# Gate rows of a residual join by broadcast loads, normalization of the next layer's input on ScalarE, and a new order of layer 0

## The chip, the cores and the metric

The kernel runs on all 8 cores of one Trainium2 chip; every core runs the same program on its own share of the data. A core has five engines with an instruction stream each: TensorE (PE), VectorE (DVE), ScalarE (ACT), GpSimd (POOL) and SyncE (SP). POOL and SP also issue the DMAs of this kernel. An engine carries out its own stream in order and waits on semaphores for the others. The metric is device time in microseconds of the slowest core. Nothing is exchanged between cores.

## What is computed

The reference is a two-layer diffusion backbone over 1536 tokens a core, 1024 wide. Layer 0 mixes with gated linear recurrences (4 HGRN2 heads of 128 and 4 GLA heads of 64), layer 1 with retention (8 heads). Around each mixer stands the same frame:

```
h_c = rms_norm(x_c, norm_w[l]) * (1.0 + sc_c) + sh_c
out_c = even_mixer(h_c, ...)        # layer 0; odd_mixer in layer 1
x_c = x_c + g_c * out_c
```

`sc`, `sh` and `g` come from the conditioning, `SiLU(cond) @ ada_w[l] + ada_b[l]`, one row of each for a segment of 256 tokens. What matters here is the join between the two layers: the output projection of layer 0, the product with the gate row `g`, the sum with x, the mean of squares over 1024 columns and its root, the normalization of layer 1's input, its turn from token rows into feature rows, and scale and shift on the way out of PSUM.

## The kernel before

The 1536 tokens are 12 blocks of 128 rows or three thirds (q = 0, 1, 2) of 512. Layer 0 goes over six head groups p, for each third and each direction of the scan. What every engine does in layer 0 and in the join is written out in a table of short names, `ORDER`, one list for each of PE, ACT, DVE and POOL, and carried out as it stands. PE's results go to eight PSUM banks in turn: an entry of PE's list waits until the entry eight places before it has been taken out of its bank.

The names that matter (digits follow them: for J and Y the block in hexadecimal, for H the third and one of 8 feature chunks):

- `J b hf`: one half (512 columns) of the output projection of block b. PE does 8 matmuls (`out_block0`, L758 in the profile), DVE multiplies the bank with the broadcast gate row `gbc0` (`gated_out`, L1558).
- `Y b`: DVE adds the old x (`residual`, L1567), ACT takes square sum, logarithm and root (`norm1`, L1010 to L1014).
- `N b`: normalization of the block, a multiply with the root by row (`normed1`, L1431, on DVE). `Y` and `N` are to be told apart: one ends at the root, the other uses it.
- `H q kc`: turn of four blocks' 128 columns (`features1`, 4 matmuls with the identity, L594), then scale and shift out of the bank: `modulate1`, L1047 on ACT and L1437 on DVE, 12 of each.
- `m l cg`: a piece of the conditioning product. `m 0 4` and `m 0 5` give the gate of layer 0, 6 rows (segments) of 1024 (`grow`); DVE adds the bias (L1462).
- `n c hf`: the gate rows. PE multiplies a column of the identity, spread over 128 columns, with `grow` in float32 (`gate_row`, L744), so that all 128 partitions hold the row of one chunk of segments, c = 0 for blocks 0 to 7 and c = 1 for blocks 8 to 11; ACT copies the bank to `gbc0` (L1063).
- `X`, `M` (last part L1495), `K` (chain of four, L1528), `S` (mask, L1536), `O` (gated output, L1545): the scan work of layer 0 on DVE. `R` is its group norm: PE L741, ACT L1162 and L1164, POOL L1885. `T` is a turn of keys.

The join takes the blocks in the order 8, 9, a, b, 0, ..., 7. Eight evictions or more of q = 2 and q = 0 can be made before block 7 is done, those of q = 1 only after it. Layer 1 then runs head by head; its first unit waits for the features of q = 0, its second for q = 1.

SP's list (`sync_program`) is written by hand. In the last group of layer 0 it stores states, loads x of the first four blocks (`x_in`, L2020, after DVE's last `M`), loads constants (L2087), four small states (L2039), cos and sin (L2091, L2092), stores the last states, and then alternates: store x of a block after the residual (L2025), load x of the block four places on once that store has landed and the block's buffer is read. POOL issues the weight loads: `Q1` is the second half of w_o (L1791), `w0` and `w1` the first two weights of layer 1 (L1890).

In layer 1 the kernel already fetches its gate rows by a store of `grow` to DRAM and two broadcast loads (`gates1`, L2045 and L2050).

Of the kernel before, what the change touches and what calls it, by code (L numbers as in the profile page):

```python
# [93 lines left out]
def gate0(n, q, d):  # L94
# [9 lines left out]
        h22 h26 h25 h20 h00 h27 h02 h21 h23 h04 h24 h07 h03 h05 h01 h06 a02 v05 b00 v00 v04 a00 q00 g020 b02 h15 h14 h16 h13 h12 h17 h10 h11 g100 b10 q01 b01  # L104
        a01 v01 q02 l42 l40 T000 a10 b11 g000 T001 v03 S0010 m10 v10 v02 g110 l41 T011 S0000 b12 S0110 g010 K001 T021 K011 a11 q11 T010 K000 a12 K010 S0100
        q10 K021 q12 S0210 S0200 m11 T020 O000 O010 a21 R000 a20 R010 K020 q21 b21 v15 S1100 T111 S1110 T100 S1000 O020 v11 g120 a22 T101 K111 b22 b20 T110
        g200 T120 K100 K110 S1210 v14 v13 R020 S1010 S1200 K120 g210 T121 K101 q22 q20 O110 v12 O100 K121 m12 g220 a31 T211 T210 b31 a30 S2110 S2000 T200 v21
        O120 S2100 R110 K200 K210 T201 v20 K211 R100 g320 b30 v25 S2010 T220 a32 K201 b32 T221 S2210 q30 m13 K220 R120 y40 K221 S2200 O210 O200 q31 g410 q32
        g300 S3000 g310 T300 z41 v24 O220 v23 k40 T311 S3110 R210 z40 S3010 R200 K311 T301 k41 q40 S3100 T310 y42 g420 K300 v22 S3200 g400 K310 T321 K301 y41
        q42 z42 T320 R220 K321 k42 O310 q41 S3210 K320 O300 v34 T400 v35 y50 S4001 O320 v30 z50 k50 v31 S4111 T411 S4000 y52 g421 S4110 K400 S4010 v32 T421  # L110
        S4011 k52 K411 T420 K421 z52 v33 T401 z51 R300 S4210 q50 S4211 K420 R320 y51 S4201 T410 q52 K401 g401 R310 S4200 K410 q51 S4101 S4100 O421 g411 g521
        O420 O411 g511 T520 S5200 O410 S5201 O401 k51 m04 R420 R411 K520 S5210 T521 O400 g500 S5211 g510 g520 K521 T511 g501 S5001 S5110 S5111 O521 O520 R421
        m05 R521 S5010 T501 S5100 R410 K511 S5000 R520 n11 T500 n10 R401 T510 K500 S5101 K501 S5011 n01 K510 J81 R400 J80 J91 O500 J90 R500 O501 Ja1 O511 O510
        Ja0 R501 Jb1 Jb0 n00 J01 J00 J10 R511 J11 R510 J20 J21 H23 J31 H25 J30 J41 J40 J50 J51 H20 J60 H01 H24 H26 H07 H00 J61 J70 J71 H22 H03 H06 H27 H21 H04
        H02 H05 H17 H16 H13 H15 H12 H10 H11 H14
# [2147 lines left out]
```

## Time and profile before

| | us |
|---|---|
| median of 3 runs (lowest, highest) | 673.26 (673.13, 675.22) |
| the profiled execution | 674.5 |
| its span on the slowest core (core 1) | 673.0 |
| spans of all cores | 667.6 to 673.0 |
| busy on core 1: PE, ACT, DVE, POOL | 600.0, 478.7, 446.7, 244.2 |

Layer 0 lies between about 60 and 320 us, the join between 317 and 380, layer 1 from 380 to about 620, and the last projection and norm behind it. All times are from the start of the span of core 1, unless another core is named. The 40 slices of the page are 16.8 us each. A mean of an instruction is its duration; where instructions of an engine follow each other without a gap, the next begins 0.06 to 0.15 us before the end of the one before, so that start to start is a little less.

### The profile page before, as it was taken

How to read it: one execution, taken by the hardware profiler on the slowest of the kernel's cores; microseconds unless marked ns; L12 is line 12 of the kernel's file. 1: busy time of each engine (PE TensorE's matmuls, PEld its weight loads, DVE VectorE, ACT ScalarE, POOL GpSimd, SP SyncE). 2: the span in 40 equal slices, each digit the busy share in tenths (PEclk: the TensorE clock that was granted, in tenths of full speed). 3: DMA queues.
4: the chain of work that ended last, by engine and by line, in shares of the span. 5: the costliest groups of instructions: out<-in, count | busy, mean ns of one | idle time of the engine just before them, and what ended most of it. 6: DMA issues, size and time to landing. Idle time of an engine off the chain costs nothing.

```text
span 673.0 us, 14183 instructions; the slowest of 8 cores (667.6 to 673.0 us)
## 1 busy us (share of the span) xinstructions
PE 600.0 (89%) x4528; PEld 358.1 (53%) x4528; DVE 446.7 (66%) x777; ACT 478.7 (71%) x842; POOL 244.2 (36%) x302
## 2 busy tenths in 40 slices
PE   0019999999999899999999699999999999997994
PEld 0017565666655576554544457464755646454442
DVE  0304658879998898886589924564756557476776
ACT  1607999998889889885475725766767566575685
POOL 6000134466765534546320003233141323304374
PEclk9999999999999999996999899999999999998898
DMA  7999335055643620539978564231534217227344
GB/s 204 208 170 229 62 63 111 18 119 103 120 92 69 107 57 2 121 79 192 277 252 227 114 108 79 56 81 34 122 60 107 48 57 142 59 76 230 130 168 177
DMA packets 41796, 79.56 MB, mean 118 GB/s; under 512 B 3534, under 2 KB 28778, under 8 KB 38908
## 3 DMA queue, kind: packets, MB, share of 16 engines
q0 software_dynamic: 7408, 40.16, 32.5%
q1 hardware_dynamic: 34316, 38.50, 18.1%
q8 instruction: 38, 0.62, 0.4%
q14 instruction: 34, 0.28, 0.1%
HBM read 90.47 MB, written 22.04 MB: 167 GB/s over the span
## 4 chain that ended last, share of the span: by engine, by line
PE 69%; ACT 10%; DMA 8%; DVE 6%; issue 5%; POOL 1%; DVEq 0%; ACTq 0%; another core or an unknown queue 0%; POOLq 0%; SPq 0%
PE P L622 19%; DMA mem<-ada_w 7%; PE P L804 6%; PE P L758 4%; PE S L622 3%; PE O L622 3%; PE Y L758 2%; PE O L898 2%; PE X L622 2%; PE X L758 2%; PE S L876 2%; PE Y L864 1%; DMA mem<-x 1%; PE O L901 1%; PE X L638 1%
## 5 line engine op out<-in xcount | busy, mean ns | idle before, releaser
L622 PE MATMUL P<-hT,mem 128*128 128x512 bf16 x736 | 170.8, 379 | 3.5 <-ACT mem L1214 2.0
L622 PEld LDWEIGHTS P<-hT,mem 128*128 128x128 bf16 x736 | 70.3, 98 | 81.9 <-issue 7.1
L1915 POOL TENSOR_TENSOR mem<-mem 128x512 bf16<-128x512 f32 x24 | 27.8, 1156 | 140.8 <-ACT mem L1253 134.4
L1812 POOL TENSOR_TENSOR xe<-mem,zero 128x8 f32<-128x8 f32 x36 | 11.2, 321 | 116.0 <-DVE mem L1473 115.9
L1473 DVE TENSOR_TENSOR_SCAN mem<-consts_sb,mem 128x516 f32<-128x516 f32 x36 | 49.9, 1387 | 4.1 <-DVE mem L1471 0.5
L1635 DVE TENSOR_TENSOR mem<-P,mem 128x512 bf16<-128x512 f32 x32 | 21.8, 683 | 38.0 <-PE P L622 38.0
L804 PE MATMUL P<-mem,hT 128*128 128x256 bf16 x384 | 45.3, 273 | 0.2 <-DVE mem L1638 0.2
L622 PE MATMUL S<-hT,mem 128*128 128x512 bf16 x176 | 40.8, 379 | 0.0
L1657 DVE TENSOR_TENSOR mem<-S,mem 128x512 bf16<-128x512 f32 x48 | 32.7, 684 | 11.6 <-PE S L876 11.4
L804 PEld LDWEIGHTS P<-mem,hT 128*128 128x128 bf16 x384 | 37.5, 98 | 5.3 <-issue 0.7
L1885 POOL TENSOR_TENSOR ogT<-ogT,mem 128x512 bf16<-128x512 bf16 x24 | 29.6, 1235 | 27.9 <-ACT mem L1164 23.0
L1649 DVE TENSOR_TENSOR mem<-X,mem 128x512 bf16<-128x512 f32 x32 | 22.1, 691 | 23.1 <-PE X L827 22.9
L576 PE MATMUL O<-scondT,mem 128*128 128x6 bf16 x160 | 5.0, 172 | 33.5 <-DMA mem<-ada_w 33.5
L758 PE MATMUL P<-mem,ogT 128*128 128x512 bf16 x144 | 34.8, 391 | 0.0
L1868 POOL TENSOR_TENSOR mem<-mem 128x512 bf16<-128x512 f32 x24 | 26.5, 1108 | 22.6 <-DVE mem L1528 22.5
L1906 POOL TENSOR_TENSOR mem<-mem 128x1024 bf16<-128x1024 bf16 x16 | 34.0, 2147 | 0.1
L622 PE MATMUL O<-hT,mem 128*128 128x512 bf16 x144 | 33.7, 379 | 0.2 <-ACT mem L1079 0.2
L1690 DVE SCALAR_TENSOR_TENSOR ogT<-O,colsA,mem 128x512 bf16<-128x512 f32 x24 | 18.0, 750 | 21.4 <-POOL mem L1915 21.4
L1229 ACT ACTIVATE mem<-Y,wtok 128x512 bf16<-128x512 f32 x32 | 20.2, 683 | 16.7 <-PE Y L844 16.7
L1494 DVE SCALAR_TENSOR_TENSOR mem<-mem 128x512 bf16<-128x512 f32 x36 | 26.6, 738 | 6.7 <-ACT mem L1127 2.9
L1243 ACT ACTIVATE mem<-O 128x512 bf16<-128x512 f32 x24 | 14.2, 591 | 22.9 <-PE S L912 16.2
L1206 ACT CAST mem<-P 128x512 bf16<-128x512 f32 x24 | 14.1, 586 | 20.4 <-PE P L804 20.4
(398 smaller groups left out, 1525.4 us busy)
## 6 DMA issues: line engine op xcount, KB each, us to landing
mem<-ada_w POOLq DMA_DIRECT2D x12, 1024.0 KB, 12.7
y<-mem SPq DMA_DIRECT2D x14, 512.0 KB, 4.2
mem<-x POOLq DMA_DIRECT2D x3, 2048.0 KB, 20.3
mem<-w_h POOLq DMA_DIRECT2D x6, 1024.0 KB, 11.0
mem<-x SPq DMA_DIRECT2D x12, 512.0 KB, 5.9
mem<-w_h POOLq DMA_DIRECT2D x8, 768.0 KB, 8.6
mem<-w_v POOLq DMA_DIRECT2D x8, 512.0 KB, 8.5
mem<-w_o POOLq DMA_DIRECT2D x4, 1024.0 KB, 12.7
```

Source lines behind the costliest of these rows:

```text
L622: mm = eng.matmul(bank[:, :], lhsT=W[:, kc, c0:c0 + 128], rhs=hT[:, kc, tok0:tok0 + 512], start=kc == 0, stop=kc == 7)
L758: mm = eng.matmul(bank[:, :], lhsT=ogT[:, ch, b * 128:(b + 1) * 128], rhs=Wo[hf][:, ch, :], start=ch == 0, stop=ch == 7)
L804: mm = eng.matmul(bank[:, j * 256:(j + 1) * 256], lhsT=hT[:, kc, (b0 + j) * 128:(b0 + j + 1) * 128], rhs=Wv1[g % 2][:, kc, :], start=kc == ...
L1473: eng.tensor_tensor_scan(out=lx[d][q], data0=starts, data1=lx[d][q], initial=0.0, op0=ALU.mult, op1=ALU.add if (d == 0) == (p < 4) else AL ...
L1494: eng.scalar_tensor_tensor(out=qt[d][q], in0=Ep[ix % 2], scalar=BIG, in1=qr[q], op0=ALU.min, op1=ALU.mult)
L1635: eng.tensor_tensor(out=xbf1[i % 2], in0=bank[:, :], in1=sinb[:, c:c + 512], op=ALU.mult).then_inc(*d_t2.up(key))
L1649: eng.tensor_tensor(out=dst, in0=RB[:, :], in1=t1_t, op=ALU.add).then_inc(*d_q.up(key))
L1657: eng.tensor_tensor(out=P1[n % 4].rearrange("p a t -> p (a t)"), in0=S[n % 2][:, :], in1=Dm[h % 2].rearrange("p a t -> p (a t)"), op=ALU.m ...
L1868: eng.tensor_tensor(out=Sn1[d][:, b0:b0 + 4, :], in0=U1[d][:, b0 + d:b0 + d + 4, :], in1=ge1[:, 8 * d + b0:8 * d + b0 + 4].unsqueeze(2).to ...
L1885: eng.tensor_tensor(out=og, in0=og, in1=rr[Ra.index(e) % 2], op=ALU.mult).then_inc(*g_r.up(e))
L1906: eng.tensor_tensor(out=qd[d].rearrange("p (s t) -> p s t", t=256), in0=q1[h % 2][:, 0:1024].rearrange("p (s t) -> p s t", t=256), in1=Er[ ...
L1915: eng.tensor_tensor(out=rs1, in0=r1[n % 2], in1=gates(h)[:, p * 512:(p + 1) * 512], op=ALU.mult).then_inc(*g_w.up((h, p)))
```

## The change

Four things:

1. The entries `n` are gone from PE and ACT. SP stores `grow` (6 x 1024) into rows of the output y that are written later anyway, waits until it has landed, and loads it back twice, each time one row for all 128 partitions (`gates0`). DVE's `gated_out` waits for these loads.
2. `N` moves from DVE to ACT (`normed1` is now an `AF.Copy` with a scale by row, L1171), and what waited for DVE's normalization (`features1`, `x_in`) waits for ACT's.
3. Of the 24 `H` evictions ACT has 9 and DVE 15.
4. The lists of PE, ACT, DVE and POOL are in a new order.

```diff
             def features1(e):
...
                 for j in range(4):
-                    pe.wait_ge(*d_n.at((1, q * 4 + j)))
+                    pe.wait_ge(*a_x1.at(q * 4 + j))
...
-            def gate_row(c, hf, bank):
-                return eng.matmul(bank[:, :], lhsT=consts[0:NSEG, C_ID + 4 * c:C_ID + 4 * c + 1].to_broadcast([NSEG, 128]),
-                                  rhs=grow[:, hf * 512:(hf + 1) * 512], start=True, stop=True)
...
+            def normed1(e):
+                b = e[1]
+                i = last_blocks.index(b)
+                act.wait_ge(*a_n.at((1, b, "r")))
...
+                else:
+                    act.wait_ge(*d_m0.end())
+                eng.activation(out=xn1[i], in_=xin[i % 4], func=AF.Copy, scale=stat[:, 12 + b:13 + b]).then_inc(*a_x1.up(b))
...
             def gated_out(e):
                 _, b, hf = e
-                dve.wait_ge(*a_u0.at(("n", 0 if b < 8 else 1, hf)))
+                dve.wait_ge(*ld_gb0[0 if b < 8 else 1].end())
...
+            def gates0():
+
+                for hf in range(2):
+                    sp.wait_ge(*d_u0.at(("m", 0, 4 + hf)))
+                eng.dma_start(out=y_d[512:512 + NSEG, :], in_=grow).then_inc(*st_gr.up(0))
+                sp.wait_ge(*st_gr.at(0))
+                sp.wait_ge(*p_u0.at(last0([x for x in units0(4) if x[0] in "qkg"])))
+                for c in (1, 0):
+                    eng.dma_start(out=gbc0[c], in_=y_d[512 + 4 * c, :].partition_broadcast(128)).then_inc(*ld_gb0[c].up("g"))
...
                     for h in range(2):
                         state1_in(h)
+                    gates0()
                     sp.wait_ge(*p_u0.at(("m", 0, 5)))
                     eng.dma_start(out=cosb, in_=cos_d[:, 0:1024]).then_inc(*ld_cs.up("c"))
```

A line of the table, DVE's around the first halves, before and after:

```diff
-        S5210 O400 M500 K521 S5211 S5110 S5001 S5111 M510 O521 O520 m05 S5100 S5010 S5000 K511 K501 S5011 K500 S5101 J80 J81 K510 Y8 J91 N8 J90 Y9 O501 Ja1
+        O400 M500 O401 K521 K520 M501 M510 S5110 S5111 S5000 m05 O521 K511 S5101 O520 K501 S5001 S5100 K500 S5011 K510 O501 S5010 J80 J81 Y8 J90 J91 O500 Y9
```

Around it POOL has `R521 R520 K511 w0 R410 R401 w1 K501 K500 R400 K510` before and `K511 R520 R521 K501 K500 R410 K510 w1 R401 R400 R501 w0` after. PE has, after its last layer 0 score, `J80 J90 O501 J81 O510 R501 O500 J91 Ja1` in the new order, and behind the last half `H04 H01 H07 H03 H24 H05 H22 H00 H23 H17 H10 H14 H12 H15 H16 H11 H13`. ACT's last six are `H03 H00 H10 H23 H16 H13`.

SP's DMAs around the new step, first before:

```order
L2020 DMA mem<-x 128x1024 x4
L2087 DMA mem<-consts 128x772
L2039 DMA mem<-s0r 128x128 x4
L2091 DMA mem<-cosT 128x1024
L2092 DMA mem<-sinT 128x1024
L2008 DMA st_g<-mem 128x4x128 x2
L2025 DMA y<-mem 128x1024 x2
```

and the same place after (`y<-mem 6x1024` is the store of the gate rows, `mem<-y` the two broadcasts):

```order
L2015 DMA mem<-x 128x1024 x4
L2094 DMA mem<-consts 128x772
L2034 DMA mem<-s0r 128x128 x4
L2040 DMA y<-mem 6x1024
L2044 DMA mem<-y 128x1024 x2
L2099 DMA mem<-cosT 128x1024
L2100 DMA mem<-sinT 128x1024
L2003 DMA st_g<-mem 128x4x128 x2
L2020 DMA y<-mem 128x1024 x2
```

The store and the loads stand behind everything that SP issued for the join, and ahead of cos and sin.

DVE behind the last key scaling, first before (L1528 is a chain, L1558 an output half, L1567 the residual, L1431 the normalization):

```order
L1536 TENSOR_TENSOR mem<-O,consts_sb 128x512
L1528 SCALAR_TENSOR_TENSOR mem<-mem,P 128x128 x4
L1528 SCALAR_TENSOR_TENSOR mem<-mem,O 128x128 x4
L1536 TENSOR_TENSOR mem<-S,consts_sb 128x512
L1528 SCALAR_TENSOR_TENSOR mem<-mem,P 128x128 x4
L1536 TENSOR_TENSOR mem<-O,consts_sb 128x512
L1558 TENSOR_TENSOR mem<-P,mem 128x512
L1558 TENSOR_TENSOR mem<-Y,mem 128x512
L1528 SCALAR_TENSOR_TENSOR mem<-mem,X 128x128 x4
L1567 TENSOR_TENSOR mem<-mem 128x1024
L1558 TENSOR_TENSOR mem<-O,mem 128x512
L1431 TENSOR_SCALAR mem<-mem,stat 128x1024
```

and after (L1523 chain, L1540 gated output, L1531 mask, L1553 output half, L1562 residual):

```order
L1523 SCALAR_TENSOR_TENSOR mem<-mem,O 128x128 x4
L1531 TENSOR_TENSOR mem<-Y,consts_sb 128x512
L1523 SCALAR_TENSOR_TENSOR mem<-mem,P 128x128 x4
L1540 SCALAR_TENSOR_TENSOR ogT<-Y,colsA,mem 128x512
L1531 TENSOR_TENSOR mem<-S,consts_sb 128x512
L1553 TENSOR_TENSOR mem<-S,mem 128x512
L1553 TENSOR_TENSOR mem<-P,mem 128x512
L1562 TENSOR_TENSOR mem<-mem 128x1024
L1553 TENSOR_TENSOR mem<-X,mem 128x512
L1553 TENSOR_TENSOR mem<-S,mem 128x512
L1540 SCALAR_TENSOR_TENSOR ogT<-O,colsA,mem 128x512
L1562 TENSOR_TENSOR mem<-mem 128x1024
```

All chains now stand ahead of the first output half, and no normalization is left between the halves.

## Rows read from the trace of the kernel before

**Rows 1.** The page, section 2: busy tenths in 40 slices, and PE's granted clock.

```profile
PE   0019999999999899999999699999999999997994
PEclk9999999999999999996999899999999999998898
```

**Rows 2.** Windows: PE, PEld, DVE, ACT, POOL busy, granted clock, DMA share, GB/s.

```profile
307.00:308.00 1.00, 1.00 (x10) 0.66 (x10) 1.00 (x3) 0.37 (x2) 0.99 (x2) 1.00 0.99 168
309.00:322.00 13.00, 13.00 (x64) 5.48 (x63) 4.65 (x13) 5.39 (x10) 8.62 (x9) 0.50 0.99 221
```

**Rows 3.** Timeline of PE: start, duration, line, out<-in, count (gate rows).

```profile
307.69 1.12 PE L744 MATMUL S<-mem,consts_sb 6*128 6x512 f32 x2
309.20 2.07 PE L744 MATMUL X<-mem,consts_sb 6*128 6x512 f32 x2
```

**Rows 4.** Timeline of PE at the end of the join; in brackets idle time before.

```profile
368.39 1.89 PE L758 MATMUL P<-mem,ogT 128*128 128x512 bf16 x8
...
373.81 0.59 PE L594 MATMUL O<-identb,mem 128*128 128x128 bf16 x4 [3.08 <-ACT hT L1047]
...
380.53 3.61 PE L622 MATMUL P<-hT,mem 128*128 128x512 bf16 x16 [1.28 <-ACT hT L1047]
```

**Rows 5.** Windows, layer 0 and the join; columns as in rows 2.

```profile
60.00:300.00 240.00, 235.13 (x2047) 145.70 (x2045) 193.58 (x331) 219.79 (x358) 117.70 (x190) 1.00 0.43 85
340.00:380.00 40.00, 35.21 (x226) 19.15 (x224) 38.20 (x50) 25.55 (x56) 3.33 (x4) 0.96 0.71 223
```

**Rows 6.** Groups by form, 340 to 420 us: busy us, mean ns, idle before.

```profile
L1010 ACT ACTIVATE mem<-mem 128x1024 bf16<-128x1024 f32 x10 | 10.5, 1054 | 11.5 <-DVE mem L1567 11.4
L1431 DVE TENSOR_SCALAR mem<-mem,stat 128x1024 bf16<-128x1024 f32 x11 | 9.8, 892 | 0.2 <-ACT stat L1014 0.2
L1437 DVE TENSOR_SCALAR hT<-P,A_l,modT 128x512 bf16<-128x512 f32 x4 | 3.1, 800 | 0.0
```

**Rows 7.** SP's queue, timeline in layer 1, and landing of L2050 (min/median/max).

```profile
583.85 0.30 SPq L2045 DMA_DIRECT2D y<-mem  x1
585.78 0.84 SPq L2050 DMA_DIRECT2D mem<-y  x2
...
DMA to landing us min/median/max: 4.0/4.5/5.0
```

**Rows 8.** SP's queue, timeline at the end of layer 0: start, duration, line.

```profile
304.16 1.96 SPq L2020 DMA_DIRECT2D mem<-x  x4
306.75 2.36 SPq L2039 DMA_DIRECT2D mem<-s0r  x4
```

**Rows 9.** DMA issues, count, size, us to landing: core 1 (306.1 on), then core 0.

```profile
mem<-x SPq DMA_DIRECT2D x1, 512.0 KB, 20.2
mem<-consts SPq DMA_DIRECT2D x1, 386.0 KB, 24.2
mem<-s0r SPq DMA_DIRECT2D x4, 64.0 KB, 23.2
...
mem<-x SPq DMA_DIRECT2D x1, 512.0 KB, 11.3
```

**Rows 10.** Timeline of POOL, its weight loads.

```profile
301.66 0.59 POOL L1791 DMA_DIRECT2D mem<-w_o  x1
...
314.61 0.59 POOL L1890 DMA_DIRECT2D mem<-w_h  x1
```

**Rows 11.** Windows; the last column is GB/s.

```profile
305.00:314.00 9.00, 9.00 (x77) 4.65 (x77) 4.24 (x9) 7.63 (x14) 6.86 (x8) 0.71 0.99 203
...
311.00:314.00 3.00, 3.00 (x31) 1.84 (x31) 0.00 (x0) 2.53 (x6) 2.88 (x4) 0.50 0.92 273
```

**Rows 12.** Timeline of DVE at the end of layer 0.

```profile
303.41 0.68 DVE L1495 SCALAR_TENSOR_TENSOR mem<-mem 128x512 bf16<-128x512 f32 x1
314.22 1.70 DVE L1528 SCALAR_TENSOR_TENSOR mem<-mem,O 128x128 f32<-128x128 f32 x4 [4.24 <-PE O L703]
```

**Rows 13.** A window over PE's stand; columns as in rows 2.

```profile
371.00:379.00 8.00, 4.45 (x55) 4.23 (x56) 7.83 (x12) 7.37 (x15) 0.00 (x0) 0.79 0.36 125
```

More of the change, by code:

```diff
@@ L103 @@
     "PE": """
[L104 to L115, printed above, removed]
+        h24 h06 h26 h23 h27 h25 h20 h21 h22 h05 h00 h01 h02 h04 h03 h07 a02 b02 v01 g020 q02 b00 v05 q00 a00 v00 h11 h17 h15 h12 h10 h16 v04 l40 h14 h13 g100
@@ L116 @@
+        O521 T501 K511 T500 O520 T510 S5101 R520 R521 K501 S5001 S5100 R410 S5011 R401 K510 R400 K500 S5010 J80 J90 O501 J81 O510 R501 O500 J91 Ja1 R500 Ja0
+        O511 R510 Jb1 Jb0 J00 J01 J11 R511 J10 H21 J21 J20 J30 H20 H25 J31 H26 H27 J41 J40 J51 J50 J61 H06 J60 H02 J70 J71 H04 H01 H07 H03 H24 H05 H22 H00 H23
+        H17 H10 H14 H12 H15 H16 H11 H13
     """,
     "ACT": """
-        h26 h22 h00 h20 h02 h04 h24 h06 a02 v05 L020 v00 s5 s6 s7 s4 e1 a00 b00 v04 q00 g020 b02 h12 h14 h10 h16 L001 L000 L021 g100 b01 q01 X001 L011 X000
@@ L458, in build_program @@
         st_y = line("st_y", last_blocks + ["half"], 16)
-        st_gr = line("st_gate_rows", ["g"], 16)
+        st_gr = line("st_gate_rows", [0, "g"], 16)
+        ld_gb0 = [line("ld_gate0_%d" % c, ["g"], 16) for c in range(2)]
         ld_gb = [line("ld_gate1_%d" % c, ["g"], 16) for c in range(2)]
@@ L483, in build_program @@
         a_n = line("act_norm", [(1, e[1], w) for e in seq("ACT", "Y") for w in ("sq", "ln", "r")])
+        a_x1 = line("act_normed1", [e[1] for e in seq("ACT", "N")])
         a_sx = line("act_sumsq0", first_blocks + [e[1] for e in seq("ACT", "s")])
@@ L508, in build_program @@
         d_gr = line("dve_grow", [(1, 4), (1, 5)])
[L509 removed]
+        d_n = line("dve_norm", [(0, b) for b in first_blocks] + [(0, e[1]) for e in seq("DVE", "c")])
         d_h = line("dve_hT", turned["DVE"])
@@ L1053, in modulate1 @@
             def modulate1(e):
-                act.wait_ge(*p_u0.at(last0([u for u in U0 if u[0] not in "yzmn"])))
+                act.wait_ge(*p_u0.at(last0([u for u in U0 if u[0] not in "yzm"])))
                 modulate(bank0(e), 1, *e[1:])
@@ L1060, in unit0 @@
                 n = u[1]
-                if u[0] == "n":
-                    act.wait_ge(*p_u0.at(last0([x for x in units0(4) if x[0] in "qkg"])))
-                    eng.copy(out=gbc0[n][:, u[2] * 512:(u[2] + 1) * 512], in_=bank[:, :]).then_inc(*a_u0.up(u))
-                elif u[0] == "v":
+                if u[0] == "v":
                     if n >= 2:
@@ L1443, in modulate1 @@
             def modulate1(e):
-                dve.wait_ge(*p_u0.at(last0([u for u in U0 if u[0] not in "yzmn"])))
+                dve.wait_ge(*p_u0.at(last0([u for u in U0 if u[0] not in "yzm"])))
                 modulate(bank0(e), 1, *e[1:])
@@ L2099, in sync_program @@
                     x_in(last_blocks[i + 3])
-            sp.wait_ge(*p_u0.at(last0([("n", c, hf) for c in range(2) for hf in range(2)])))
+            sp.wait_ge(*st_gr.at(0))
             eng.dma_start(out=grow, in_=ada_b_d[1, 2048:3072].partition_broadcast(NSEG)).then_inc(*ld_gr.up(1))
```

87 lines of the change are left out of this document (45 added, 42 removed).

## The prediction

> **What bounds the kernel now.** I read the page first. TensorE (PE) is busy 89% of the span and nearly full in every slice from the third on, except slice 22 (370 to 387 us), and its clock row shows dips there and in slice 18 (303 to 320 us) [rows 1]. So only what gives PE time back can help, and two places are on offer. The second view was PE's granted clock in short stretches around the end of layer 0: it is 1.00 (2.4 GHz) until 308 us and 0.50 (1.2 GHz) from 309 to 322, with PE busy all the while [rows 2]. The timeline of PE has the gate rows right there: L744 takes 1.12 us at the full clock and 2.07 us at half [rows 3]. The third view was the timeline of PE behind the join: the last output half ends at 368.39 + 1.89 = 370.28 us (call such an end E), then PE stands 3.08 us for a bank that ScalarE (ACT) has yet to empty, and at the end 1.28 us for ACT's evictions, and layer 1 begins at 380.53 [rows 4]. Between 340 and 380 us PE stands 4.8 us in all, nearly all of it behind E, and DVE is 96% busy [rows 5]. So up to E the join is paced by PE; DVE is only near.
>
> **Work removed from PE and DVE.** The four gate rows cost PE 1.05 us each at the full clock and 2.0 at half (start to start, a little less than the durations): 2 x 1.05 + 2 x 2.0 = 6.1 us, all of it on the path, since PE never waits there [rows 3]. If the half clock goes with them, the 13 us at 0.50 carry 6.5 us of full-speed work; the whole prize is 13 - 6.5 for the clock and 4 x 1.05 for the rows, 10.7 us. DVE loses 12 normalizations at 0.892 us (10.7 us) and gains 3 evictions at 0.80 (2.4 us) [rows 6]. ACT loses 4 copies and 3 evictions of 512 columns, and gains 12 normalizations. The trace has none on ACT; its nearest row is the square over the same 128x1024, 1.054 us [rows 6], so I take 1.05, with 0.89 (DVE's own) and 2.1 (twice the square) as ends. A block then costs ACT 2.1 us and three short instructions, against PE's two halves of 1.73, 3.45 us: hidden. At the upper end it would be 3.15 and the short ones, no slack left, and ACT would pace the join, up to 0.4 us a block slower.
>
> **Behind the join.** In E's terms, by the new order: DVE does J71 and the residual until E + 2.2 us, ACT square, logarithm, root and normalization until E + 5.3, PE turns the last four blocks between 5.5 and 8.5. DVE has 11 evictions left at 0.72 us start to start, to E + 10.1; ACT six at 0.66, to E + 9.3. The second projection of layer 1 needs them all: E + 10.4. Before, the first began at E + 10.25 and the second 1.73 us later, E + 12.0 [rows 4]. So 15 against 9 gives 1.5 us, and 0.3 us slower normalization is swallowed.
>
> **What is added: a round trip through DRAM.** The rows go from SyncE's (SP's) queue to DRAM, SP waits until they have landed, and two broadcasts of 512 KB come back. DVE's first output half (J80) waits for the one of chunk 1. Queued behind it on DVE are all later output halves, residuals and the last layer 0 evictions; PE comes to a stop when it wants J80's bank again, eight bank uses on, at Ja1. Behind SP's wait stand cos, sin, two state stores and the store and reload of x; the first of these that anyone needs is the reload for the fifth block, 14 us of PE's work behind Ja1, and has time. In a quiet queue the round trip is short: in layer 1 the same write is issued at 583.85, the broadcasts at 585.78, and they land after 4.0 and 5.0 us [rows 7]: 1.93 + 4.0 = 5.9 us.
>
> But here the queue is not quiet. On core 1 SP issues four x blocks at 304.16, then constants and four small states until 309.1 [rows 8]. The fourth x block lands 20.2 us after its issue, the constants after 24.2, and the states, 64 KB each, after 23.2 [rows 9]. 64 KB do not take 23 us by themselves: the queue hands out its work in turn, and the gate rows are put right behind the states, where cos stood, at about 309. When is the queue empty then? GpSimd's queue shares the wires: 1 MB of w_o is issued at 301.66, and 0.75 MB of w_h each at 311.62 and 314.61 [rows 10]. In the new order both w_h loads stand behind the state scaling of K510, which I put at 317.8 and 322 us. So from about 312 SP's queue has the wires alone. Ahead of the gate rows are w_o and SP's own 2.75 million bytes, 3.8 in all; at 203 GB/s over the 9 us from 305 on [rows 11] 1.83 are through by 314. In the 3 us up to 314, w_o being done, it went at 273 GB/s [rows 11]; the rest at that rate takes 7 us, until 321. The write lands at 322, SP issues the broadcast at 322.3, and chunk 1 lands after 4.0 us if it is alone and about twice as long beside the first w_h: 326.3 to 330.3. I take the middle, G = 328.3.
>
> **When is J80 wanted?** The new order leaves on DVE, behind the last key scaling (which ends at 304.1 now [rows 12] and, with three masks fewer ahead of it, about 303): eight masks (0.6), four chains (1.6), three gated outputs (0.7) and the gate row addition (0.6), 14 us; with 1.4 us of waiting for TensorE and ACT it reaches J80 at 318.4. The 4.24 us that DVE idles there now come at PE's half clock [rows 12] and are gone. PE has J80 done at 313.6 and comes to Ja1 at 322.4. With G = 328.3 it resumes at 329.1: 6.7 us of standing. That costs clock as well: behind the stand of 3.08 us at 370 us the clock is 0.79 in the mean of 8 us, 1.7 us of lost work [rows 4, 13]; for a longer one I take 2.4 us (1.7 to twice that).
>
> **Sum** on core 1, the slowest. From Ja1 to E PE has 20 halves x 1.725 = 34.5, seven turns x 0.22 = 1.5, three statistics 0.7 and one layer 0 output 1.1, together 37.8 us. E = 329.1 + 37.8 + 2.4 = 369.3, against 370.28: -1.0 us; behind the join -1.5; sum -2.5 us. Layer 1 is left alone. The searched order of layer 0 I price at nothing more, with 2 us either way: PE stands 4.9 us in all between 60 and 300 us [rows 5], so there is little to win, and each entry is still there. The profiled execution took 674.5 us (1.5 beyond the span), the median is 673.26, 1.2 lower. Forecast: 673.3 - 2.4 = 670.9 us.
>
> **A rule beside the clock row.** The granted clock falls at 308.9 while PE is busy 1.00 [rows 2]. The Trainium skill, TensorE: Matmul & The Clock Gate (Part 1: The HAM clock gate), lets the clock follow how busy PE has been, and a full PE keep it; by that rule the fall here has no reason, and the trace disagrees. By that rule the gate rows are no cause either, and the dip may come again without them; that is a rival of its own below. My sum does not rest on it, as the wait for the gates swallows what comes before it.
>
> **Rivals.**
> *No wait* (17%). The round trip is over before 318.4, as the quiet rows allow: 309 + 5.9 = 314.9 [rows 7]. Then Ja1 runs at 322.4, E = 360.2, with 1.5 us behind the join -11.6 us: 661.7. For it: on core 0 the fourth x block lands after 11.3 us, not 20.2 [rows 9]. Against it: the slowest core sets the time, and there the constants need 24.2.
> *No wait, but the dip stays* (5 of these 17). Something else in the last small matmuls of layer 0 lowers the clock, as it falls with PE busy [rows 2]: the 6.5 us stay lost, 661.7 + 6.5 = 668.2. This is what the rule above would lead to here.
> *Late gates, slower* (30%). The write lands as late as the states do now, 309 + 23.2 = 332.2, and the broadcast 4.0 to 5.9 us on: G = 336 to 338. E = 338 + 0.8 + 40.2 = 379, less 1.5: +7.2 us, 680.5; with G = 336, +5.2, 678.5. It decides from G = 330.8 on; for it speaks that w_h may come earlier than I put it, or the other cores of the chip take the bandwidth; against it that w_h is behind K510 in the new order.
> *The new order makes a wait of its own* (13%), in layer 0 or with ACT behind the join, where N and features share it; -2 to +4 us, about 674.
> *Short wait* (40%) is the forecast, its own range G = 326 to 331: 668.5 to 673.5.
>
> **Numbers.** A measurement of this kernel can tell 0.3%, 2 us. Faster: 25 of the short wait's 40, all 17, 4 of the new order's 13: 0.46. Same: 11, 4 of the late gates, 5: 0.20. Slower: 4, 26, 4: 0.34. The range has to hold both ends of the round trip: 661 to 681.
>
> **What would show it.** In the trace after: DVE's first L1553 with idle time ahead that a DMA ended, PE's stand ahead of its ninth bank use, and how long after its issue the 24 KB write lands (quiet 1.9 us, mine 13). No fall of the clock before that stand would put it down to the gate rows. E to the second projection should be 10.4 us. The forecast is wrong if DVE never waits for the broadcast on the slowest core, or if w_h is issued before 315.

## The result, and the profile after

The changed kernel takes **679.78 us** in the median of five runs (677.20 to 762.98); the kernel before took 673.51 us in the same session (673.13 to 675.22). The ratio is 1.0064, with a 95% interval of 1.0042 to 1.0086: **slower by 0.6%, 4.3 us**. The forecast was 670.9 us, faster. (In some executions of any program on eight cores one die runs at a lower clock and the time is longer, as in the 762.98 here; every ratio below leaves these out, a median may hold them.)

The profiled execution took 677.2 us, with these spans:

```profile
core 1: 670.6 us, clock 0.989
core 5: 675.7 us, clock 0.978
```

All that follows is core 5, the slowest, unless said. First SP's queue and the landing of L2044, which answer to [rows 8]:

```profile
303.46 2.78 SPq L2015 DMA_DIRECT2D mem<-x  x4
306.28 0.49 SPq L2094 DMA_DIRECT2D mem<-consts  x1
306.81 2.76 SPq L2034 DMA_DIRECT2D mem<-s0r  x4
309.72 0.53 SPq L2040 DMA_DIRECT2D y<-mem  x1
322.89 0.88 SPq L2044 DMA_DIRECT2D mem<-y  x2
...
333.21 4.46 SPq L2020 DMA_DIRECT2D y<-mem  x2
343.24 0.34 SPq L2015 DMA_DIRECT2D mem<-x  x1
...
DMA to landing us min/median/max: 7.3/8.3/9.4
```

The 24 KB store is issued at 309.72 and the broadcasts 13.2 us later. DVE, in its timeline, idles 9.95 us for them, and later for three reloads of x, where in the kernel before (core 1) it waited for no transfer between 316 and 385 us:

```profile
330.45 0.69 DVE L1553 TENSOR_TENSOR mem<-S,mem 128x512 f32<-128x512 f32 x1 [9.95 <-DMA mem<-y]
348.52 1.23 DVE L1562 TENSOR_TENSOR mem<-mem 128x1024 f32<-128x1024 f32 x1 [1.69 <-DMA mem<-x]
356.02 1.23 DVE L1562 TENSOR_TENSOR mem<-mem 128x1024 f32<-128x1024 f32 x1 [2.05 <-DMA mem<-x]
365.76 1.22 DVE L1562 TENSOR_TENSOR mem<-mem 128x1024 f32<-128x1024 f32 x1 [2.22 <-DMA mem<-x]
```

PE's timeline answers to [rows 4]: the stand for w_o (issued at 305.89 in the new order, at 301.66 before [rows 10]), the stand for the gates, the last output halves (E = 369.26 + 3.62 = 372.88, against 370.28), and the waits behind them.

```profile
320.81 1.89 PE L754 MATMUL P<-mem,ogT 128*128 128x512 bf16 x8 [2.74 <-DMA mem<-w_o]
331.29 3.57 PE L754 MATMUL S<-mem,ogT 128*128 128x512 bf16 x8 [4.44 <-DVE mem L1553]
...
369.26 3.62 PE L754 MATMUL O<-mem,ogT 128*128 128x512 bf16 x16
...
377.40 0.58 PE L597 MATMUL S<-identb,mem 128*128 128x128 bf16 x4 [2.46 <-DVE hT L1432]
379.74 0.58 PE L597 MATMUL S<-identb,mem 128*128 128x128 bf16 x4 [1.75 <-ACT mem L1171]
383.10 3.87 PE L625 MATMUL P<-hT,mem 128*128 128x512 bf16 x16
```

The windows answer to [rows 2, 13] (columns: stretch, length, busy of PE, PE's weight loads, DVE, ACT and POOL, granted clock, DMA share, GB/s). The fall of the clock at 309 is gone, on all cores; there is one around the stand for the gates, and the loss behind E stays.

```profile
309.00:322.00 13.00, 9.01 (x84) 4.99 (x82) 7.53 (x18) 6.18 (x10) 11.87 (x12) 1.00 1.01 228
329.00:337.00 8.00, 5.71 (x17) 2.11 (x18) 6.26 (x8) 3.12 (x7) 0.00 (x0) 0.57 0.96 220
371.00:379.00 8.00, 4.41 (x45) 2.90 (x43) 7.72 (x11) 7.10 (x15) 0.00 (x0) 0.86 0.45 150
```

The chain of waits (start, length, what) says it shortest. It goes from the store of the gate rows to the broadcast, to a store of x, to another, to a reload of x, and ends in ACT's normalization; PE has 10.8 us of it between 309.72 and 379:

```profile
309.72 13.05 DMA y<-mem
322.89 7.27 DMA mem<-y
...
343.67 6.01 DMA y<-mem
...
350.23 7.34 DMA y<-mem
357.70 7.96 DMA mem<-x
...
378.44 1.16 ACT mem L1171
```

The chain of the kernel before, which I had not read, already had a link of this kind:

```profile
350.82 1.65 DVE mem L1431
352.54 9.19 DMA mem<-x
362.19 1.23 DVE mem L1567
```

A reload of x waits for the normalization and the store of the block four earlier and takes up to 9 us. DVE was busy until that reload landed, so no wait showed there [rows 5], but the loop of store, reload and next store was already closed.

### The profile page after: what moved, and what is told of

Its sections match the earlier page's. It is cut to its first block, busy times and chain, and to the rows that moved or that the text cites. A ratio compares the mean times of both kernels' runs of the same rounds, so it can differ in the third digit from the quotient of the medians.

```text
span 675.7 us, 14127 instructions; the slowest of 8 cores (670.3 to 675.7 us)
## 1 busy us (share of the span) xinstructions
PE 593.8 (88%) x4520; PEld 355.2 (53%) x4520; DVE 443.0 (66%) x768; ACT 488.6 (72%) x847; POOL 241.0 (36%) x302
## 4 chain that ended last, share of the span: by engine, by line
PE 66%; DMA 13%; ACT 8%; DVE 6%; issue 5%; SPq 1%; POOL 0%; DVEq 0%; ACTq 0%; POOLq 0%
PE P L625 20%; DMA mem<-ada_w 6%; PE P L800 6%; PE O L625 4%; DMA y<-mem 4%; PE P L754 3%; PE Y L625 2%; PE S L625 2%; PE O L894 2%; PE X L625 2%; PE Y L754 2%; PE S L872 1%; PE P L641 1%; PE Y L860 1%; PE X L754 1%
## 5 line engine op out<-in xcount | busy, mean ns | idle before, releaser
L625 PE MATMUL P<-hT,mem 128*128 128x512 bf16 x776 | 180.3, 379 | 2.2 <-ACT mem L1221 2.0
L625 PEld LDWEIGHTS P<-hT,mem 128*128 128x128 bf16 x776 | 74.2, 98 | 85.1 <-issue 6.8
L1468 DVE TENSOR_TENSOR_SCAN mem<-consts_sb,mem 128x516 f32<-128x516 f32 x36 | 53.6, 1488 | 4.1 <-DVE mem L1466 0.5
L1814 POOL TENSOR_SCALAR mem<-mem,lbt 128x512 f32<-128x512 f32 x24 | 21.2, 886 | 82.4 <-ACT mem L1104 82.4
L1630 DVE TENSOR_TENSOR mem<-P,mem 128x512 bf16<-128x512 f32 x32 | 21.9, 684 | 38.0 <-PE P L625 38.0
L1489 DVE SCALAR_TENSOR_TENSOR mem<-mem 128x512 bf16<-128x512 f32 x36 | 28.2, 784 | 7.8 <-ACT mem L1120 5.5
L754 PE MATMUL P<-mem,ogT 128*128 128x512 bf16 x120 | 28.7, 388 | 2.7 <-DMA mem<-w_o 2.7
L1863 POOL TENSOR_TENSOR mem<-mem 128x512 bf16<-128x512 f32 x24 | 25.3, 1057 | 13.3 <-DVE mem L1523 13.2
## 6 DMA issues: line engine op xcount, KB each, us to landing
mem<-w_h POOLq DMA_DIRECT2D x6, 1024.0 KB, 10.5
```

The costliest lines, as they stand in the source:

```text
L625: mm = eng.matmul(bank[:, :], lhsT=W[:, kc, c0:c0 + 128], rhs=hT[:, kc, tok0:tok0 + 512], start=kc == 0, stop=kc == 7)
L754: mm = eng.matmul(bank[:, :], lhsT=ogT[:, ch, b * 128:(b + 1) * 128], rhs=Wo[hf][:, ch, :], start=ch == 0, stop=ch == 7)
L1468: eng.tensor_tensor_scan(out=lx[d][q], data0=starts, data1=lx[d][q], initial=0.0, op0=ALU.mult, op1=ALU.add if (d == 0) == (p < 4) else AL ...
L1489: eng.scalar_tensor_tensor(out=qt[d][q], in0=Ep[ix % 2], scalar=BIG, in1=qr[q], op0=ALU.min, op1=ALU.mult)
L1630: eng.tensor_tensor(out=xbf1[i % 2], in0=bank[:, :], in1=sinb[:, c:c + 512], op=ALU.mult).then_inc(*d_t2.up(key))
L1863: eng.tensor_tensor(out=Sn1[d][:, b0:b0 + 4, :], in0=U1[d][:, b0 + d:b0 + d + 4, :], in1=ge1[:, 8 * d + b0:8 * d + b0 + 4].unsqueeze(2).to ...
```

## The experiments

To compare many kernels I cut each profiled execution into three: when PE begins its first output half (J80), from there to E, and from E to the end of the core's span. Each figure is the median of the eight cores, read from their PE timelines; for e17 it is that of cores 2, 3, 6 and 7, whose clock held. Differences are to the first row.

| kernel | ratio to before (95%) | J80 | J80 to E | E to end |
|---|---|---|---|---|
| before | 1 | 315.7 | 52.9 | 301.1 |
| changed | 1.0064 (1.0042–1.0086) | 312.1 | 58.5 | 301.9 |
| e1 gates first | 1.0102 (1.0071–1.0133) | 312.6 | 60.1 | 302.2 |
| e3 old order, gates first | 1.0041 (1.0018–1.0065) | 311.5 | 59.8 | 301.0 |
| e4 gate rows bf16 | 0.9990 (0.9972–1.0008) | 313.1 | 53.3 | 302.4 |
| e5 norm on ACT only | 1.0039 (1.0021–1.0056) | 315.1 | 53.0 | 304.2 |
| e6 gates first, loads late | 1.0089 (1.0054–1.0125) | 313.5 | 58.4 | 303.8 |
| e7 loads late | 1.0044 (1.0025–1.0063) | 315.3 | 53.8 | 304.5 |
| e8 gate rows in new order | 1.0069 (1.0046–1.0092) | 318.2 | 52.7 | 303.0 |
| e9 norm as before | 1.0300 (1.0255–1.0346) | 314.0 | 69.2 | 306.5 |
| e10 gates behind x | 1.0092 (1.0063–1.0121) | 311.6 | 62.3 | 301.0 |
| e12 new order alone | 1.0075 (1.0048–1.0102) | 316.8 | 54.8 | 303.2 |
| e14 ACT's queue | no ratio | 311.6 | 58.8 | 301.2 |
| e15 round trip, norm on DVE | 1.0086 (1.0055–1.0117) | 312.7 | 62.1 | 301.0 |
| e16 weights early | 1.0156 (1.0122–1.0191) | 313.4 | 64.4 | 300.8 |
| e17 new order, weights early | 1.0057 (1.0035–1.0079) | 318.7 | 52.8 | 302.2 |
| e18 gates first, weights late | 0.9995 (0.9976–1.0013) | 311.4 | 56.0 | 301.3 |
| e19 weights late | 1.0056 (1.0030–1.0083) | 312.7 | 55.0 | 306.1 |
| e20 first weights at 331 | 0.9992 (0.9978–1.0006) | 310.9 | 55.0 | 300.4 |
| e21 value weights at 363 too | 0.9973 (0.9952–0.9994) | 310.9 | 51.4 | 301.9 |

### First batch: is it the wait for the gates?

**e1**, the changed kernel with the round trip at the head of SP's queue:

```diff
+                    gates0()
                     for b in last_blocks[0:4]:
                         x_in(b)
...
-                    gates0()
```

> The changed kernel with one step moved: SP stores the gate rows and issues the two broadcasts ahead of the four x loads, constants and states, not behind them. Theory QUEUE (the round trip is late only because it stands behind 2.75 MB in SP's queue): the store lands 2 us after its issue at about 306, the broadcasts by 314, DVE's first output half has no DMA ahead of it, PE's stand of 4.4 us at 327-331 and the half clock behind it (6.8 us, 3.4 us of work) are gone: 7.8 us below the changed kernel, about 671 where that has 679 and before 673.5. Theory ORDER (the new order of layer 0 and of the join costs by itself, above all w_o, issued 4 us later, for which PE waits 2.7 us): at most 3 us below the changed kernel, 676 or more.

It took 681.26 us, slower than the changed kernel, where both theories had it faster. The wait for the gates is gone and the clock does not fall at 309, but SP and DVE (core 4) show what took its place:

```profile
309.51 2.12 SPq L2015 DMA_DIRECT2D mem<-x  x4
...
320.14 15.18 SPq L2003 DMA_DIRECT2D st_g<-mem  x2
335.42 3.63 SPq L2020 DMA_DIRECT2D y<-mem  x2
345.11 0.34 SPq L2015 DMA_DIRECT2D mem<-x  x1
```

```profile
350.37 1.22 DVE L1562 TENSOR_TENSOR mem<-mem 128x1024 f32<-128x1024 f32 x1 [10.83 <-DMA mem<-x]
```

The x loads start 6 us later, SP needs 15 us to hand over two state stores, the first store of x leaves at 335 and the fifth block comes at 350. So my rival "no wait" was the worst mistake of the forecast: it priced 661.7 us for a condition that gives 681.

**e3**, the kernel before with the round trip at the head of SP's queue, and nothing else of the change:

```diff
-                dve.wait_ge(*a_u0.at(("n", 0 if b < 8 else 1, hf)))
+                dve.wait_ge(*ld_gb0[0 if b < 8 else 1].end())
...
+                    gates0()
                     for b in last_blocks[0:4]:
                         x_in(b)
```

> The kernel before in its own order, with one edit: the gate rows come by the round trip through DRAM, issued ahead of the x loads, and the four gate row matmuls and copies are gone. Normalization stays on VectorE, 12 and 12 evictions. If the gate rows are what lowers PE's clock at 309 us, the fall is gone and 10.7 us of PE's path with it, less what DVE, 96% busy in the join, then holds back (0.1 to 0.3 us a block): 664 to 667. If the clock falls anyway, only the rows' own time is won: 667 to 670. If round trips as such cost, no better than 673.

678.74 us, the last of the three cases. Without the gate rows PE is at J80 4.2 us earlier, and the join takes 6.9 us longer.

**e4**, the kernel before with the gate rows as a bf16 product:

```diff
-                return eng.matmul(bank[:, :], lhsT=consts[0:NSEG, C_ID + 4 * c:C_ID + 4 * c + 1].to_broadcast([NSEG, 128]),
-                                  rhs=grow[:, hf * 512:(hf + 1) * 512], start=True, stop=True)
+                return eng.matmul(bank[:, :], lhsT=identb[0:NSEG, 4 * c:4 * c + 1].to_broadcast([NSEG, 128]),
+                                  rhs=growb[hf], start=True, stop=True)
```

> The kernel before with its four gate rows in bfloat16 instead of float32 (the gate is rounded to bfloat16), still 6 rows of the array by 512 columns, still in the same places. Theory FORM (float32 matmuls lower the clock): no fall at 309 us, rows take 0.22 us instead of 1.05 to 2: 664 to 666. Theory SMALL (six rows of 128 in use, or the small matmuls of the last group, lower it): the fall of 10 to 14 us stays, and only the rows' time is won, 3 to 6 us: 667 to 670.

673.88 us, no change, where both theories had the kernel faster by the rows' own time: PE is at J80 2.6 us earlier, and most of it is lost behind (E to end grows by 1.3). A gate row costs a third of [rows 3], and the clock falls all the same (core 2: PE's timeline, and in a window length, PE busy, clock, DMA share and GB/s):

```profile
307.37 0.38 PE L745 MATMUL S<-mem,identb 6*128 6x512 bf16 x1
```

```profile
309.00:316.00 7.00, 5.18 (x48) 0.54 0.97 252
```

So the float32 form of the gate rows does not cause the half clock at 309; e12 and e8, which keep the rows, have it too, and e3, which has none, still has a shorter one (3 to 7 us instead of 10 to 14) on every core. It is gone only where the rows are gone and the order is new, as in the changed kernel and e1. What causes it stays open.

**e5**, the kernel before with normalization on ACT alone:

```diff
-                eng.tensor_scalar(out=xn1[i], in0=xin[i % 4], scalar1=stat[:, 12 + b:13 + b], scalar2=None, op0=ALU.mult).then_inc(*d_n.up((1, b)))
+                eng.activation(out=xn1[i], in_=xin[i % 4], func=AF.Copy, scale=stat[:, 12 + b:13 + b]).then_inc(*a_x1.up(b))
```

> The kernel before with one edit: the normalization of layer 1's input is on ScalarE, right behind each block's statistics; order, gate rows and 12 + 12 evictions stay. PE paces the join, so nothing is won up to its last output half; behind it the last normalization ends later (1.15 against 0.75 us, behind a queue on ScalarE): 673 to 675. If DVE paced the join, 669 to 671.

677.03 us: 2.6 us slower, more than the 673 to 675 expected, and all of it stands behind E (304.2 against 301.1). PE waits there for ACT (core 7), 4.94 where [rows 4] has 3.08:

```profile
374.56 0.58 PE L595 MATMUL O<-identb,mem 128*128 128x128 bf16 x4 [4.94 <-ACT hT L1048]
378.19 0.59 PE L595 MATMUL P<-identb,mem 128*128 128x128 bf16 x4 [0.91 <-ACT mem L1179]
```

### Second batch: which part of the change?

**e6** and **e7** take cos, sin, constants and first states out from ahead of the join, in e1 and in the kernel before:

```diff
                 if 1 <= i < NB - 3:
                     x_in(last_blocks[i + 3])
+                if i == 4:
+                    eng.dma_start(out=cosb, in_=cos_d[:, 0:1024]).then_inc(*ld_cs.up("c"))
+                if i == 5:
+                    eng.dma_start(out=sinb, in_=sin_d[:, 0:1024]).then_inc(*ld_cs.up("s"))
...
```

> The changed kernel with the gate rows' round trip at the head of SP's queue, and with cos, sin, the constants and the first states (1.6 MB) taken out of the queue ahead of the join and issued between the later reloads of x. RELOAD (once the gates are there, the join is held by the chain store of an x block, landing, reload, which stands behind these loads in SP's queue; with the gates first and the loads still there DVE idled 10.8 us for x before the ninth block): the first store of x is issued near 325 instead of 335, no wait of DVE for x is over 1.5 us, the last output half ends near 364 and the kernel takes 668 to 672 us, faster than the kernel before. BANDWIDTH (the bytes are too many wherever they stand): the waits for x move to the blocks beside which cos and sin now load, and it takes 677 to 681, as with the gates first alone. NORM (ScalarE paces the join and its end): no wait for x, yet 674 to 678.

> The kernel before with only the loads of cos, sin, constants and first states moved behind the reloads. It has no wait of DVE for a transfer in the join on its slowest core, as its own clock loss at 309 to 322 us gives the transfers time. RELOAD: nothing or a little to gain, 672 to 674. BANDWIDTH: the loads meet the reloads in the join instead, 674 to 677.

680.52 and 678.30 us. RELOAD in this form is refuted: 1.6 MB fewer ahead of the first store of x shorten e1's join by 1.6 us only, and E to end grows by 1.6 and 3.4 us. Bytes moved into the join cost at least as much as bytes ahead of it.

**e8** keeps all of the change but the round trip: PE and ACT make the gate rows again.

```diff
-        ... R520 R521 K501 S5001 S5100 R410 S5011 R401 ... Jb1 Jb0
+        ... R520 n11 R521 n10 K501 S5001 S5100 R410 S5011 n01 R401 ... Jb1 Jb0 n00
```

> The changed kernel with its order, its normalization on ScalarE and its 15 and 9 evictions, but the gate rows made by TensorE and ScalarE again, beside the last R of layer 0; no round trip. ROUND TRIP (the wait for the gates, 9.95 us on DVE, is what turned the gain into a loss): PE no longer stands ahead of its ninth bank use; 673 to 675. NORM (normalization on ScalarE costs 2 to 3 us on its own, as in the kernel before, and the new order 2 more by a later w_o): 676 to 679, as slow as with the round trip.

679.71 us, ratio 1.0069, as the changed kernel. Against my theory of that moment the round trip alone decides nothing: it gives what it takes. **e9**, normalization back on DVE, was spoilt by my own order (each normalization so close behind its residual that DVE waited 13.7 us for ACT's root over the 12 blocks on core 6) and says nothing on its question:

```diff
-        ... Y8 J90 J91 O500 Y9 ...
+        ... Y8 J90 J91 N8 O500 Y9 ...
```

> The changed kernel with its order of layer 0 and its round trip, but normalization on VectorE again and 12 and 12 evictions as before. ROUND TRIP: 677 to 679, with DVE's wait for the gates of 8 to 11 us and the half clock behind it. NORM: the wait for the gates is there, but the end of the join is 2 to 3 us shorter: 674 to 676.

### Third batch: the order alone, other places for the gates

**e12** is the kernel before with the new order and nothing else; **e15** is e9 mended, each normalization a block later (e9 against e15):

```diff
-        ... J80 J81 Y8 J90 J91 N8 O500 Y9 O510 Ja0 N9 Ja1 Ya ...
+        ... J80 J81 Y8 J90 J91 O500 Y9 N8 O510 Ja0 Ja1 Ya N9 ...
```

> The kernel before with only the order changed: the order of layer 0 and of the join from the changed kernel, gate rows on TensorE, normalization on VectorE a block behind its residual, 12 and 12 evictions. ORDER (the new order itself costs): PE begins its first output half 2.5 us later than before (318.2 against 315.7 in the median core, as with the gate rows in the new order) and the kernel takes 675.5 to 678. NORM (only normalization on ScalarE costs): 673 to 675, as before.

> The changed kernel with normalization on VectorE, each a block behind its residual (in the run before with normalization on VectorE it stood too close and every block waited 1.2 us for ScalarE's root), and 12 and 12 evictions. NORM: the stretch behind the last output half, 302.0 us in the median core of the changed kernel, shrinks to 300 to 301, and the kernel takes 675 to 677. ROUND TRIP (the wait for the gates and what follows it is all): 677 to 680, the stretch behind the last output half unchanged.

e12: 679.28 us, 1.0075. The three parts grow by 1.1, 1.9 and 2.1 us: the order that I had taken for free costs 5 us by itself. In SP's queue (core 4) the first store of x goes out early but its block's reload follows only 13.8 us later; in the kernel before it is 6.75 (second piece, core 1):

```profile
327.12 4.17 SPq L2025 DMA_DIRECT2D y<-mem  x2
340.90 0.34 SPq L2020 DMA_DIRECT2D mem<-x  x1
```

```profile
331.12 2.00 SPq L2025 DMA_DIRECT2D y<-mem  x2
337.87 0.34 SPq L2020 DMA_DIRECT2D mem<-x  x1
```

e15 is no faster than the changed kernel (1.0086 and 1.0064, the intervals overlap). From J80 to E it takes 62.1 us with normalization on DVE, against 58.5 on ACT, so there ACT is no burden; behind E DVE is 1 us better (301.0 against 301.9), the shrinking that NORM forecast, though not its time.

**e10** puts the round trip right behind the four x loads in the old order; **e14** gives it to ACT's own queue and leaves SP's alone (its edit in ACT's program):

```diff
+                if e == ("R", 5, 2, 1):
+                    gates0_out()
+                if e == ("T", 5, 1, 0):
+                    gates0_in()
```

> The kernel before with the gate rows by a round trip, as in the run with the old order and the gates first, but with the store and the two broadcasts right behind the four x loads in SP's queue, ahead of constants, states, cos and sin. CHAIN (with the gates first the x loads were held up by 6 us, and the join from its first half on PE to its last, 59.8 us in the median core against 52.9 before, paid for it by waits for x): the x blocks come as early as before, DVE waits for the gates instead until about 325, the join shrinks to some 55 us; 673 to 676. BYTES (the extra megabyte in a time when the DMA engines are 90% busy and more costs its 4 us wherever it stands): the join stays at 58 to 60 us, 677 to 680.

> The kernel before with the gate rows by a round trip that ScalarE's own DMA queue carries: the store behind its R521 at about 304 us, the broadcasts behind its T510 at about 310.5; SP's queue stays as it is in the kernel before. CHAIN (it is the place in SP's queue that costs): gates there by 320, x as early as before, no wait of DVE over 2 us; 669 to 672, faster than before. BYTES: the two queues share the same engines, the extra megabyte delays x and the first store of x by some 4 us, and the join takes 57 us or more; 675 to 679.

e10 took 680.24 us with a join of 62.3: BYTES, and more. On core 4 the store is issued at 304.63 and SP goes on at 326.50: 21.9 us with only 2 MB ahead of it in its queue, where the changed kernel needs 13.2 with 2.75. GpSimd's loads were beside it, w_o at 299.8 and w_h at 309.8 and 312.6. e14's five times (676.75 to 698.86) are too spread for a ratio, but its join of 58.8 us is that of BYTES. ACT's queue on core 0:

```profile
304.66 0.57 ACTq L1170 DMA_DIRECT2D y<-mem  x1
...
312.34 1.13 ACTq L1176 DMA_DIRECT2D mem<-y  x2
...
DMA to landing us min/median/max: 14.5/18.2/21.9
```

A queue of its own does not pass the others: the 24 KB take up to 7.7 us (1.9 in quiet queues [rows 7]), each broadcast 14.5 or more. The Trainium skill, DMA: Bandwidth & Descriptors (Issuing engines are not separate DMA queues), says that transfers of all issuing engines run on the same sixteen DMA engines; the trace agrees.

### Fourth batch: GpSimd's weight loads

By then I suspected w_h, which the new order moves from 311.6 and 314.6 [rows 10] to 318.7 and 326.9 (changed kernel, core 5), close to the first stores of x. **e16** and **e17** move it back (in the changed kernel and in e12), **e18** and **e19** take it out of the stretch (in e3 and in the changed kernel).

```diff
-        ... K521 K520 B50 R420 Q1 R421 K511 R520 R521 K501 K500 R410 K510 w1 R401 R400 R501 w0 R500 R510 R511
+        ... K521 K520 B50 R420 Q1 R421 K511 R520 w0 R521 K501 w1 K500 R410 K510 R401 R400 R501 R500 R510 R511
```

In e18, on the kernel before's order (in e19 likewise, w1 skipped and issued behind the join):

```diff
-        ... K521 R420 A50 Q1 R421 B50 R521 R520 K511 w0 R410 R401 w1 K501 K500 R400 K510 R500 R501 R511 R510
+        ... K521 R420 A50 Q1 R421 B50 R521 R520 K511 R410 R401 w1 K501 K500 R400 K510 R500 R501 R511 R510 w0
...
+                elif e == ("w", 1):
+                    continue
...
             load_v1(1)
+            load_l1(1)
```

> The changed kernel with GpSimd's two loads of layer 1's first head weights (w_h, 0.75 MB each) moved in its order from 318.7 and 326.9 us to about 311.6 and 314.4, where the kernel before has them. WEIGHTS (the new order's fault is that w_h runs beside the first stores and reloads of x): the reloads find the engines free, but the gates land later, near 334, as w_h now runs beside them; in sum 677 to 681. ROUND TRIP (w_h is no matter): 677 to 679, gates at 330 as before.

> The kernel with only the order changed (gate rows on TensorE, normalization on VectorE), and w_h at about 311 and 314 us as in the kernel before. WEIGHTS: the first store of x lands 6 to 8 us after its issue instead of 13.8, DVE's wait of 3.96 us for the fifth block of x is gone, and the kernel takes 673.5 to 675.5 instead of 679.3. ORDER (something else in the new order costs): 678 to 680.

> The old order with the gate rows by a round trip at the head of SP's queue, and w_h behind the last GpSimd entry of layer 0 (near 341 us) and behind the last turn of the join (near 380). WEIGHTS and BYTES agree here: 1.5 MB less between 304 and 330, so x and its first store come up to 7 us earlier; the join shrinks from 59.8 towards 54 us, and the kernel takes 671 to 675, possibly faster than the kernel before. CLOCK (standing of PE and the half clock behind it set the join, wherever the bytes are): 677 to 680 as before.

> The changed kernel with w_h late as in the run beside this one. WEIGHTS: the broadcasts land in 5 us rather than 8 as no w_h is beside them, gates at 327 on the slowest core, no wait of DVE for x; 673 to 675.5. CLOCK: 676 to 678.

e16 took 685.32 us, more than either theory: the store now lands after 23.3 us (310.08 to 333.40, core 2), the gates come at 338.3. So the late w_h did help the round trip, as forecast. e17 is better than e12 by 1.2 us in the ratio (1.0057 against 1.0075) and the intervals overlap: the place of w_h is at most a part of what the new order costs. That part would be the join. On e17's cores 2, 3, 6 and 7 DVE waits at most 1.85 us for the fifth block of x (0.76 to 4.56 on the cores of e12) and the join takes 52.8 us, as in the kernel before; but PE begins it 3 us later than there. e18 is the find: **673.21 us**, ratio 0.9995, against 678.74 and 1.0041 in e3, by 1.5 MB moved. (By the ratios that is 3 us, by the medians of two sessions 5.5.) What SP's and GpSimd's queues did from 314 to 330 us is in the table of queues (packets, MB, share of the sixteen engines), e3 (core 4) first, then e18 (core 7):

```profile
q0 software_dynamic: 243, 1.30, 58.3%
q1 hardware_dynamic: 437, 1.61, 42.2%
```

```profile
q1 hardware_dynamic: 2649, 4.83, 101.1%
```

The engines are full in both. GpSimd's queue takes 58% of their time for 1.30 MB; without it SP's moves 4.83 MB in the same 16 us. e19's join shrinks likewise (58.5 to 55.0), but E to end grows by 4.2 us and the time is that of the changed kernel. On its core 4 w_h and w_v are issued at 354.38 and 355.28, DVE waits 4.57 us for a reload of x at 368.15, and PE behind E stands 1.17 and 1.54 us for DVE's output halves; no run tests whether that is all of it.

**e20** and **e21**, on e18, take bytes from beside the late reloads: w_h's first load at about 331 instead of 347, then also w_v at about 357 (core 3) instead of 351 (core 4 of e20).

```diff
-        ... R400 K510 R500 R501 R511 R510 w0
+        ... R400 K510 R500 w0 R501 R511 R510
...
+            pool.wait_ge(*p_j.at((0, last_blocks[9], 1)))
             load_v1(0)
```

> As the run with the gates first and w_h late (673.2 us), but the first of the two w_h loads moved from about 346.8 us to about 331, where the engines stood idle for 3 us. It is to take 0.75 MB from beside the last reloads of x, for which VectorE still waited 2.60 and 1.91 us at 359.8 and 364.3. BYTES IN THE JOIN: these two waits go or shrink to under 1 us, 670 to 672.5, faster than both kernels. SHIFTED WAIT: the load meets the first reloads instead and VectorE waits there, 673 to 676.

> The kernel of the run beside it, and GpSimd's load of layer 1's first value weights (w_v, 0.5 MB) held until the tenth block's last output half (about 363 us) instead of 347. BYTES IN THE JOIN: another 0.5 MB less beside the reloads, 669.5 to 672. LATE WEIGHTS: TensorE wants w_v at about 385, the load takes 11 us and meets the last two reloads and w_v's neighbours; if it is late PE stands at the first value projection, 672 to 675.

672.58 us (twelve runs, level with before) and **670.29 us** (twelve runs, 668.92 to 673.06): 0.9973 with an interval of 0.9952 to 0.9994, just faster than the kernel before and clearly faster than the changed one; e20's and e21's intervals overlap. The join takes 51.4 us. One wait of DVE for x over 2 us is left (core 3), and the chain is mostly PE's up to 351 us; a reload still stands in it:

```profile
342.85 1.23 DVE L1568 TENSOR_TENSOR mem<-mem 128x1024 f32<-128x1024 f32 x1 [2.81 <-DMA mem<-x]
```

```profile
357.25 0.76 DVE mem L1432
358.06 7.93 DMA mem<-x
366.09 1.24 DVE mem L1568
```

## Why the prediction was wrong

**Right, on core 5.** The round trip: store issued 309.72 (309 forecast), broadcasts 322.89 (322.3), w_h behind the state scaling (318.7 and 326.9; 317.8 and 322). PE resumes 0.84 us behind G (0.8). The late wait swallows the whole prize of the gate rows and the clock, as said, and the half clock with it costs what it was given: 2.3 us between 331.3 and 335.9 (2.4, with a little luck: its base, the 1.7 us from [rows 13], counts time in which PE stood).

**Wrong, but swallowed by the wait.** J80 is done at 315.2, not 313.6; PE comes to Ja1 at 326.85, not 322.4, as it also stood 2.74 us for w_o, which the new order issues 4 us later and which the prediction left out; DVE is ready for the gates at 320.5, not 318.4. So the stand at Ja1 is 4.44 us, not 6.7. The start of PE's first output half moved by 3.5 us in the median core.

**The terms of the sum.** G is 330.45, not 328.3: the broadcast landed in 7.3 us, the slow half of my 4.0 to 8.0. From there to E it took 41.6 us (331.29 to 372.88) instead of 37.8 + 2.4; nearly all of these 1.4 us more are short stands of PE, 0.82 of them in one piece at 357 us for a bank that DVE empties behind a late reload of x. The last term, -1.5 us behind the join, was zero: E to the first projection is 10.22 us, 10.25 before. Normalization takes ACT 1.15 us, not 1.05, and its three short instructions and gaps another 0.8:

```profile
L1171 ACT ACTIVATE mem<-mem,stat x12: 1134/1150/1152, 338.5 to 378.4; 128x1024 bf16<-128x1024 f32 x12
```

From 370.5 to 379.6 ACT does nothing but squares, roots and normalizations, one block in 3.0 us, and its last ends at E + 6.7, where I had E + 5.3; the evictions end at E + 11.4 on DVE and E + 11.3 on ACT, not 10.1 and 9.3. Sum of the misses: 2.15 + 1.4 + 1.5 = 5.1 us; the profiled execution was 677.2 where the steps gave 674.5 - 2.5 = 672.0, 5.2 apart. The time itself is that of my rival "late gates" (678.5 to 680.5), but not its mechanism: G stayed short of its 330.8, and inside the range of the short wait, which with this G gives 673.0.

**The steps that failed.** First, "up to E the join is paced by PE". In the changed kernel this cost the 1.4 us above, as the late gates held PE back anyway; where they do not, it costs far more. With the gates early (e1, e3) PE's gain of 3 to 4 us ahead of J80 came back as 7 us of join: the stores and reloads of x did not keep up, and the DMA engines were full (share 0.99 in [rows 11]). So the rival "no wait" was priced at 661.7 and measured 681. e18 and e21, which take weight loads out of that stretch, get the time back. I had read that share, and used it to time the round trip, but not to ask what a megabyte more does to the x blocks, nor read the chain, where the reload stood with 9.19 us. Second, the term behind the join: normalization on ACT "hidden" and 15 against 9 a gain of 1.5 us. In the changed kernel it gave nothing, and on its own, with 12 and 12 evictions, it costs 3.1 us behind E (e5). Third, "the searched order of layer 0 I price at nothing more": alone it costs 5 us (e12). Weight loads moved into the join may be a part of that (e17); which entries make the rest is open.

The sign I had set for the clock is not met in its plain form: no fall came before the stand, which was to put it down to the gate rows, but e3 has a fall without them.

The parts do not add: the round trip in the old order (e3) +2.8 us, ACT +2.6, order +5.1 make 10.5; the kernel with all has +4.3. That a late start in one hides the other, as each of them ends at the same x blocks, is my reading; no run shows it.

## What to carry to other kernels

Before pricing a gain on the busiest engine, read the chain of waits for links that are transfers, even where no engine idles for them: a buffer that is stored and reloaded closes a loop with its own period. With the DMA engines as busy as here (shares of 0.96 to 1.01), each added transfer had a price wherever it was put in a queue; ask first which one can go out of that stretch altogether. A forecast that an order found by search costs nothing needs a run of that order alone.
